# First feed-forward product with the weights as the stationary operand, its result turned

**Trace summary.** How to read it: one execution, slowest core, us unless ns; L and a number is a source line. 1 busy time by engine, 2 the same in 40 slices (tenths; PEclk the granted TensorE clock), 3 DMA queues, 4 the chain that set the end, 5 groups by cost and what they waited for, 6 DMA issues and landing times.

```text
span 2686.7 us, 31017 instructions
## 1 busy us (share of the span) xinstructions
PE 2619.6 (98%) x12189; PEld 2135.4 (79%) x12189; DVE 1559.9 (58%) x1767; ACT 1214.1 (45%) x1639; POOL 10.8 (0%) x62
## 2 busy tenths in 40 slices
PE   5799999999999999999999999999999999999999
PEld 0478777888888888888888888888888888888887
DVE  0489779876445555555655775556555554455554
ACT  1346554544433444444444664544444443334443
POOL 0000000000000000000000000000000000000000
PEclk7899999999999999999999999999999999999999
DMA  9899639787555556555554674445555555555554
GB/s 398 332 358 329 211 110 374 268 280 268 182 194 188 188 187 204 188 188 188 172 188 146 198 255 133 134 157 188 176 185 199 178 200 188 193 192 194 187 188 141
DMA packets 254816, 566.11 MB, mean 211 GB/s; under 512 B 9967, under 2 KB 25068, under 8 KB 242156
## 3 DMA queue, kind: packets, MB, share of 16 engines
q1 hardware_dynamic: 252164, 562.87, 61.4%
q10 hardware_dynamic: 2538, 1.65, 0.2%
HBM read 562.39 MB, written 2.10 MB: 210 GB/s over the span
## 4 chain that ended last, share of the span: by engine, by line
PE 92%; DMA 3%; DVE 3%; ACT 1%; issue 1%; ACTq 0%; DVEq 0%
PE acc L481 83%; PE tp L520 3%; DMA w_raw<-in_w_ada_dram 2%; DVE w_lo L432 1%; DVE acc_ada L1642 1%; PE sc L3178 1%; PE acc L2709 1%; PE sc L3272 0%; PE sc L3273 0%; PE sc L2886 0%; PE sc L3288 0%; DMA w_raw<-in_w_out_dram 0%; DMA w_raw<-in_w_in_dram 0%; PE tp L2873 0%; PE acc L2994 0%
## 5 line engine op out<-in xcount | busy, mean ns | idle before, releaser
L432 DVE TENSOR_TENSOR w_lo<-w_raw,w_hi 128x1024 fp32r<-128x1024 f32 (+2 forms) x878 | 1052.5, 1217 | 568.4 <-ACT w_hi L427 560.5
L427 ACT ACTIVATE w_hi<-w_raw 128x1024 fp32r<-128x1024 f32 (+2 forms) x878 | 911.4, 1054 | 896.4 <-PE acc L481 734.5
L481 PE MATMUL acc<-w_hi,h_hi 128*128 128x512 f32 (+2 forms) x2268 | 712.5, 395 | 11.0 <-DVE w_lo L432 6.5
L481 PE MATMUL acc<-w_lo,h_hi 128*128 128x512 f32 (+2 forms) x2268 | 698.1, 389 | 0.0
L481 PE MATMUL acc<-w_hi,h_lo 128*128 128x512 f32 (+2 forms) x2268 | 697.6, 389 | 0.0
L481 PEld LDWEIGHTS acc<-w_lo,h_hi 128*128 128x128 f32 x2268 | 426.3, 188 | 88.6
L481 PEld LDWEIGHTS acc<-w_hi,h_lo 128*128 128x128 f32 x2268 | 426.4, 188 | 88.5
L481 PEld LDWEIGHTS acc<-w_hi,h_hi 128*128 128x128 f32 x2268 | 415.8, 189 | 94.8 <-issue 8.1
L481 PE MATMUL acc<-w_hi,f_hi 128*128 128x512 f32 x864 | 268.6, 392 | 0.0
L481 PE MATMUL acc<-w_lo,f_hi 128*128 128x512 f32 x864 | 266.1, 389 | 0.0
L481 PE MATMUL acc<-w_hi,f_lo 128*128 128x512 f32 x864 | 266.1, 389 | 0.0
(11 more groups left out here) (453 smaller groups left out, 1681.6 us busy)
## 6 DMA issues: line engine op xcount, KB each, us to landing
w_raw<-in_w_ff_dram SPq DMA_DIRECT2D x128, 1024.0 KB, 5.1
w_raw<-in_w_in_dram SPq DMA_DIRECT2D x108, 1024.0 KB, 5.1
w_raw<-in_w_ada_dram SPq DMA_DIRECT2D x96, 1024.0 KB, 7.2
w_raw<-in_w_ffn_gate_dram SPq DMA_DIRECT2D x44, 1024.0 KB, 5.1
w_raw<-in_w_ffn_up_dram SPq DMA_DIRECT2D x44, 1024.0 KB, 5.1
w_raw<-in_w_ffn_down_dram SPq DMA_DIRECT2D x44, 1024.0 KB, 4.9
w_raw<-in_w_out_dram SPq DMA_DIRECT2D x32, 1024.0 KB, 5.1
w_raw<-in_w_up_fox_dram SPq DMA_DIRECT2D x8, 1024.0 KB, 5.0
```

The lines of the kernel that those rows point to most:

```text
L427: nc.scalar.activation(dst, src, ACT.Copy).then_inc(hi_done, 1)
L432: nc.vector.tensor_tensor(dst, src, hi.bitcast(F32), ALU.subtract).then_inc(lo_done, 1)
L481: last = nc.tensor.matmul(acc[b][:, t, 0:width], st[:, kt, t * P:(t + 1) * P], w[:, slot, kt - 2 * j, 0:width], start=(kt == 0 and n == 0) ...
```

**Timings so far.**

- median of 3 runs: 2688.55 us (2687.24 to 2688.88)
- the profiled execution: 2688.42 us, its span 2686.7 us
- mean granted TensorE clock: 0.986 of full speed
- first product, part 0: from 484 to 668 us of the span
- first product, part 1: from about 847 to 1027 us
- DMA: 566 MB, mean 211 GB/s

**Computes.**

```python
h = modulate(rmsnorm(x, g_norm_ffn[l]), shift_f, scale_f)      # 256 x 2048
f = jnp.square(jax.nn.relu(h @ w_ff1[l])) @ w_ff2[l]           # 2048 x 8192, then 8192 x 2048
x = x + gate_f[:, None, :] * f
```

**Modification.** The weights become the stationary operand (four blocks of 128 x 128 a k tile) and h the moving one: 256 columns, all tokens. The three products of a block are added in one half of a bank: block 0 and 1 in the first bank of acc[b], 2 and 3 in the second. The result stands as hidden columns x tokens, as the second product wants it. The transposes of `relu` and their waits go; `relu` becomes `hid`, at the same place, and a new semaphore `f_made` counts VectorE's f_lo. The early start on `ff_first_hi` goes as well.

```diff
-        relu = place("relu", [P, NT, CW], F32, 64)
+        hid = place("hid", [P, 4, T], F32, 64)
...
             def relu_drain(c):
 
                 act.wait_ge(half_used, c.times(8, ff_half).val(8))
-                if not (c.known() and c.k == 0):
-                    tp_wait(act, c.times(2, ff_use - 1))
+                r = c + ffc
+                if not r.known() or r.k:
+                    act.wait_ge(S("f_made"), r.val())
                 a = c + ff_acc
-                nc.scalar.activation(relu[:], acc[a.slot(2)][:], ACT.Relu).then_inc(acc_free[a.slot(2)], 2)
+                nc.scalar.activation(hid[:].rearrange("p (a b) c -> p a (b c)", a=2), acc[a.slot(2)][:], ACT.Relu).then_inc(
+                    acc_free[a.slot(2)], 2)
 
             def f_hi_out(c):
-                for b in range(2):
-                    bank, _ = tp_wait(act, c.times(2, ff_use + b))
-                    nc.scalar.activation(f_hi[:, bass.ds(c.times(4).val(2 * b), 2), :],
-                                         bank[:].rearrange("p (a b) -> p a b", a=2), ACT.Copy).then_inc(
-                                             S("f_hi_done"), 1)
-
+
+                act.wait_ge(S("relu_squared"), (c + ffc).val(1))
+                nc.scalar.activation(f_hi[:, bass.ds(c.times(4).val(), 4), :], hid[:], ACT.Copy).then_inc(
+                    S("f_hi_done"), 1)
...
                     elif j == 4 and part == 1:
-
+                        act.wait_ge(S("f_made"), 16)
                         for c in range(4):
                             act.dma_start(gfin[c][:], A["g_final"][c * CW:(c + 1) * CW].partition_broadcast(P)).then_inc(
...
-                V.tensor_tensor(relu[:], relu[:], relu[:], ALU.mult).then_inc(S("relu_squared"), 1)
+                V.tensor_tensor(hid[:], hid[:], hid[:], ALU.mult).then_inc(S("relu_squared"), 1)
 
             def f_lo_out(c):
-                r = c + ffc
-                for b in range(2):
-                    dve.wait_ge(S("f_hi_done"), r.times(2).val(b + 1))
-                    cols, u = bass.ds(c.times(4).val(2 * b), 2), c.times(2, ff_use + b)
-                    V.tensor_tensor(f_lo[:, cols, :], tp[u.slot(2)][:].rearrange("p (a b) -> p a b", a=2),
-                                    f_hi[:, cols, :].bitcast(F32), ALU.subtract).then_inc(tp_free[u.slot(2)], 1)
+
+                r, cols = c + ffc, bass.ds(c.times(4).val(), 4)
+                dve.wait_ge(S("f_hi_done"), r.val(1))
+                V.tensor_tensor(f_lo[:, cols, :], hid[:], f_hi[:, cols, :].bitcast(F32), ALU.subtract).then_inc(
+                    S("f_made"), 1)
...
                         for p in range(3):
                             turn(p)
-                        pe.wait_ge(S(tag + "_first_hi"), 1)
-                    else:
-                        pe.wait_ge(S(tag + "_ready"), j + 1)
+                    pe.wait_ge(S(tag + "_ready"), j + 1)
...
-            def turn_relu(c):
-
-                r = c + ffc
-                pe.wait_ge(S("relu_squared"), r.val(1))
-                for b in range(2):
-                    TR(pe, c.times(2, ff_use + b), grid(relu, 2 * b * P))
+            def hidden_half(h, b, j):
+
+                pe.wait_ge(lo_done, h.val(1))
+                slot = h.slot(RING)
+                for block in range(4):
+                    cols = slice(block * P, (block + 1) * P)
+                    dst = acc[b][:, block // 2, block % 2 * T:(block % 2 + 1) * T]
+                    for kt in (2 * j, 2 * j + 1):
+                        for n_th, (w, st) in enumerate(((w_hi, h_hi), (w_lo, h_hi), (w_hi, h_lo))):
+                            last = MM(dst, w[:, slot, kt - 2 * j, cols], st[:, kt, :], start=kt == 0 and n_th == 0 and block % 2 == 0,
+                                      stop=kt == KD - 1 and n_th == 2 and block % 2 == 1)
+                last.then_inc(half_used, 1)
+
+            def hidden_chunks(first):
+
+                def chunk(c):
+                    is_first = first is not None and c.known() and c.k == 0
+                    a = c + n.acc
+                    pe.wait_ge(acc_free[a.slot(2)], a.round(2).times(2).val())
+                    for j in range(KD // 2):
+                        if is_first:
+                            first[0](j)
+                        hidden_half(c.times(8, n.half) + j, a.slot(2), j)
+                        if is_first:
+                            first[1](j)
+
+                chunk_loop(pe, 8, 8, chunk)
...
-                weights(8, KD, h_hi, h_lo, late=turn_relu, first=modulated_ahead("ff", use) if part == 0 else (None, None),
-                        lo_there=(lambda: pe.wait_ge(S("ff_ready"), 1)) if part == 0 else None)
-                use = ff_use + 16
+                hidden_chunks(modulated_ahead("ff", use) if part == 0 else None)
+                use = ff_use
                 all_split = use
 
                 def before(j):
                     if j in (0, HALF1 // P // 2 - 2):
-                        wait_hidden(all_split - (2 if j == 0 else 0))
+                        pe.wait_ge(S("f_made"), ffc + (7 if j == 0 else 8))
 
                 def during_ff2(j):
-                    if j == 1:
-                        turn_relu(At(7))
-                    elif 4 <= j < 8 and part == 0:
+                    if 4 <= j < 8 and part == 0:
                         gate_sum(GATE_F, all_split, j - 4)
```

More of the change, by code:

```diff
@@ L1134, in relu_drain @@
                 act.wait_ge(half_used, c.times(8, ff_half).val(8))
-                if not (c.known() and c.k == 0):
-                    tp_wait(act, c.times(2, ff_use - 1))
+                r = c + ffc
+                if not r.known() or r.k:
+                    act.wait_ge(S("f_made"), r.val())
                 a = c + ff_acc
-                nc.scalar.activation(relu[:], acc[a.slot(2)][:], ACT.Relu).then_inc(acc_free[a.slot(2)], 2)
+                nc.scalar.activation(hid[:].rearrange("p (a b) c -> p a (b c)", a=2), acc[a.slot(2)][:], ACT.Relu).then_inc(
+                    acc_free[a.slot(2)], 2)
             def f_hi_out(c):
-                for b in range(2):
-                    bank, _ = tp_wait(act, c.times(2, ff_use + b))
-                    nc.scalar.activation(f_hi[:, bass.ds(c.times(4).val(2 * b), 2), :],
-                                         bank[:].rearrange("p (a b) -> p a b", a=2), ACT.Copy).then_inc(
-                                             S("f_hi_done"), 1)
+                act.wait_ge(S("relu_squared"), (c + ffc).val(1))
+                nc.scalar.activation(f_hi[:, bass.ds(c.times(4).val(), 4), :], hid[:], ACT.Copy).then_inc(
+                    S("f_hi_done"), 1)
+            ffc = 0
             for part in range(2):
@@ L1192, in _ @@
                     use += 4
+                ffc += 8
             def first_fox(j):
@@ L1718, in positions, with split_sbuf @@
                     link(V.tensor_scalar(ang[:, 1, t, :], inv[:], pos_f[:, t:t + 1], None, ALU.mult))
[L1720 to L1724, removed]
-                else:
-                    link(V.tensor_copy(hi, src))
+            def split_sbuf(src, hi, lo, done):
+                link(V.tensor_copy(hi, src))
                 V.tensor_tensor(lo, src, hi.bitcast(F32), ALU.subtract).then_inc(done, 1)
@@ L1733, in piece @@
                     split_sbuf(ttmp[p % 2][:], h_hi[:, 2 * p:2 * p + 2, :], h_lo[:, 2 * p:2 * p + 2, :],
-                               S(tag + "_ready"), S("ff_first_hi") if tag == "ff" and p == 0 else None)
+                               S(tag + "_ready"))
                 return piece
@@ L3026, in _ @@
             ffc = 0
-            def turn_relu(c):
-                r = c + ffc
-                pe.wait_ge(S("relu_squared"), r.val(1))
-                for b in range(2):
-                    TR(pe, c.times(2, ff_use + b), grid(relu, 2 * b * P))
+            def hidden_half(h, b, j):
[21 more added lines that the diff above has]
+                chunk_loop(pe, 8, 8, chunk)
+                n.half += 64
+                n.acc += 8
             def wait_hidden(upto):
```

**Forecast.** The prediction took TensorE's instruction spacing as the bound: 16 chunks of products minus removed transposes gave +5.3 us, the late start +0.35, on the median 2688.55, thus 2694.2 us, range 2692.5 to 2695.6; wider range 2690 to 2704.

**Outcome.** New time over old: 1.0034, so close to no change.

The changed kernel takes 2698.76 us (median of 8 runs, or 2698.22 us without one disturbed run of 10474 us, which is left out of the ratio), against 2688.93 us for the kernel before beside it: ratio 1.0034, 95% interval 1.0024 to 1.0044. It is slower by some 9 us. The forecast was 2694.2 us, slower, its own range 2692.5 to 2695.6: the direction came true, the size is above what the sum allowed.

A forecast was written before the change was run, and what follows sets the result against it.

The forecast's parts named there:

- The bound and the place: Whole kernel and changed stage: TensorE, busy 98% of the span, bounds both; time moves with the spacing of its instructions.
- The spacing of 256 columns: Changed stage's products: 192 matmuls a chunk at 119.7 ns, 22.98 us against 21.78, +1.20 us a chunk, +19.2 us in 16.
- rival D: Changed stage: loads of w dearer than loads of h, 125 ns a matmul, +22 us, 2710.5 us; chance 0.07.
- The transposes: Changed stage: 128 transposes of relu, 16 groups of 0.87 us on TensorE's chain, are removed, saving 13.9 us.
- The late start: Start of part 0: the first matmul now waits for ff_ready, not ff_first_hi, +0.35 us, bounds 0.3 to 0.8.
- The cold start: Start of part 0 at low granted clock: no fixed part seen, so doubling matmuls costs less, up to 0.1 us back.
- Rival B: TensorE's own instruction stream becomes the bound in the stage's loop: +10.6 us more, 2704.8 us; chance 0.13 for both forms.
- The second form: The doubled loop body no longer stays loaded: 4 jumps back at up to 5.2 us each, +21 us at most.
- Rival C: Changed stage: the fixed 13 ns a matmul is not paid, 111 ns spacing, -21.1 us, 2667.5 us; chance 0.07.
- ScalarE's new wait: At 1034 of part 1, ScalarE waits for f_made 16 before four gfin DMA issues: at most 1.22 us, costed at 0.

The follow-up runs named there:

- early_start: The changed kernel with TensorE starting on the high half of the first piece again, waiting for h_lo only ahead of the third matmul: 2694.34 us, ratio 1.002.
- the run after: First profiled execution of the changed kernel, no further edit: 2698.76 us, ratio 1.0034 to the kernel before.
- after_again: The changed kernel run and profiled again with no edit: ratio 1.0036 to the kernel before.
- the changed kernel's three: Three profiled executions of the changed kernel, no edit between them: ratios 1.0034, 1.0036 and 1.0026 to the kernel before.
- moving_128: The changed kernel with each 256-column matmul cut in two of 128 columns, 384 matmuls and loads a chunk: 3333.15 us, a single run.
- after_padded: The changed kernel with 24 unused semaphore increments at the start of TensorE's instructions, moving what follows by 1.5 KB: ratio 1.0027, mean 2696.5 us.

**Why the prediction was right, and where it was short.**

The direction and the mechanism came true, the size only for the stage itself: 5.3 us measured where the sum had 5.65, while the whole moved by 8 to 10.

- **The bound and the place.** TensorE alone, by spacing, was right; no engine took its place.
- **The spacing of 256 columns.** I took 119.7 ns from line 3178, between 119.3 and 120.0. It is 120.0, the upper bound: +0.39 us a chunk, +6.2 us in 16, where I had +5.3. The fixed part of 13.3 ns a matmul, the same for 512 and 256 columns, holds, whether the stationary tile is h or w: rival D falls, by the changed kernel alone.
- **The transposes.** 16 x 0.87 us are gone from the chain, as costed.
- **The late start.** 0.36 us in place of 0.35; early_start takes it back.
- **The cold start.** I gave it up to 0.1 us back; it gives more. At the low clock a 256-column matmul takes 213 ns, half of a 512-column one, so doubling costs nothing there, and the clock was full sooner: some 3.5 us after the first matmul before (484.04 to 487.5), 2.2 us in the run after, and at once in after_again. From the first matmul to the end of the first half-load are 4.62 and 4.58 us before, and 4.10, 3.16 and 4.09 us in the changed kernel's three. Counted from xs, that end comes 0.5 us sooner than before in the mean (8.04 us, before 8.51), where the late start and the prices at the full clock (24 x 120.0 against 12 x 226.7 ns) would make it 0.5 us later. The next half-loads, between the transposes of xs, give 0.3 us more: before, they took up to 2.78 us, not 2.72. 6.2 + 0.36 - 1.3 = 5.3 us, what the stretch measures. The forecast of the stage (5.65) was high by 0.3, one term low and one high.
- **Rival B** falls in both forms. 169.92 us pass with no idle time of TensorE, and from 582 to 672 us, two turns of the loop, the DMA queues after show weights alone, as in the earlier trace rows: the doubled body is not fetched again.

```profile
q1 hardware_dynamic: 9916, 24.62, 80.5%
```

  The second form is real one doubling further on. In moving_128 a turn is 1536 loads and matmuls; at both jumps back of part 0 TensorE stood still for 1.8 and 1.7 us, and the profile shows nothing that it waited for ("issue"); an instruction packet came in beside each. In its part 1 no gap shows. The first of them, in the timeline:

```profile
821.29 0.48 PE L3035 MATMUL acc<-h_hi,w_hi 128*128 128x128 f32 x1 [1.80 <-issue]
```

- **Rival C**, the fixed part is not paid, falls with the 120.0 ns. The rule of the Trainium skill beside it ("TensorE: Matmul & The Clock Gate", "Back-to-back issue gap", columns/2.4 + 2.5 ns) is stated for a lone matmul and does not hold for these streams of loads and matmuls: 13.3 ns was measured where it has 2.5. The floor that I took for this rival, 111 ns, was real.
- **ScalarE's new wait.** From its copy for half 4 (1041.5) to the first DMA issue (1042.40) it waited 0.9 us for `f_made`, under the 1.22 us that I allowed, and TensorE saw nothing of it.
- **What was mis-sized: the whole.** The time moved by 8 to 10 us, the stage by 5.3. Some 3 us are thus in no term of my sum. Of these, 0.3 us lie outside the span. By the table the others can't be in the rest; by subtraction they would be in the front, where nothing was changed and where single executions scatter by 5 us (480.0 to 484.9). The mean times say the same: early_start, with the same 256-column matmuls, stands 5.0 us (standard error 0.8) over the kernel before and has none of them; after_padded has 7.0. That it is where a program's instructions or data lie was only argued, and the padded run didn't settle it: the cause stays open. So besides the cold start, the step that fell short is a term that the sum did not have: the stages ahead of the changed one, taken to be as before. The later ones were. The stated range reached the measured time only with the upper end that was there for rival B, which was not the cause: that was luck.

**What to carry to other kernels.**

Price a change of tile shape by start-to-start spacing, and look for a row of the very shape anywhere in the trace: line 3178 gave the price to 0.3%. Turning the operands round saves transposes but doubles the number of matmuls when fewer columns can stream; here a chunk's products rose by 1.26 us (21.78 to 23.04), all of it the 13.3 ns of 96 more matmuls, against 0.87 us of transposes. The price is the matmul and its load, so the way out is fewer matmuls: load a stationary tile once for everything that it multiplies, and keep matmuls of one width together. And look at the granted clock in every part of a stage before one stretch is taken for the whole: in moving_128 the same code cost 82 us a chunk in one part and 43 in the other.

**What the runs showed of the hardware.**

- At the full clock a 128x128 load and its matmul came no closer than some 110 ns to the next pair, however few the columns: 111 ns at 15 columns and 111.6 at 128 (part 1 of moving_128). The transposes of `relu`, 8 in 0.87 us, stand at 109.
- The floor follows the granted clock: in moving_128 128 columns take 213 ns at 0.50 and 111.6 at 1.00. At 0.50, 256 columns take 213 ns as well (487.25 to 488.95 in the run after). Of the widths run here, 256 is the narrowest that lies above the floor at the full clock. The Trainium skill ("TensorE: Matmul & The Clock Gate", "LDWEIGHTS") gives a load 128/1.2 = 107 ns; the 111 ns at the full clock are near it, the 213 at the low one aren't.
- A nearly gapless stream can stay at the low level. Part 0 of moving_128 began at a granted clock of 0.50 and ran all its 664 us there, 82 us a chunk, with TensorE idle for 3.5 us in all; part 1, the same code, began at 1.00 and kept it, 43 us a chunk. Bursts of 12 such matmuls between wider ones ran at 1.00. Each part is one case in one run, and what decides was not tested.
- Alternating 512 and 256 columns takes 352.8 ns a pair where the two alone are 346.7, whether the moving tile is in one piece or two.
